# State-space output projection that carries the next mixture's norm and router inside it

**Profiler page.** How to read it: one execution, slowest core, us unless ns; L and a number is a source line. 1 busy time by engine, 2 the same in 40 slices (tenths; PEclk the granted TensorE clock), 3 DMA queues, 4 the chain that set the end, 5 groups by cost and what they waited for, 6 DMA issues and landing times. The chain is left out here.

```text
span 3899.5 us, 59710 instructions
## 1 busy us (share of the span) xinstructions
PE 3524.1 (90%) x23273; PEld 3010.9 (77%) x23273; DVE 1410.3 (36%) x2324; ACT 1195.8 (31%) x1948; POOL 1190.7 (31%) x772
## 2 busy tenths in 40 slices
PE   5989999996999999988999987797997499999996
PEld 3588888774999999968989983565554499999995
DVE  2256566635211111123014439786443511111112
ACT  3134444421222322232222220564212122222232
POOL 0100000002544445531110019695000155554442
PEclk8999999997999999989999998998998699999998
DMA  8110000138888888853122339655333388888885
GB/s 306 44 41 9 11 9 7 48 116 330 293 292 292 288 293 292 293 202 101 66 77 80 86 122 404 252 190 194 139 141 118 143 283 287 293 292 292 291 289 194
DMA packets 335442, 731.17 MB, mean 188 GB/s; under 512 B 24685, under 2 KB 82498, under 8 KB 316546
## 3 DMA queue, kind: packets, MB, share of 16 engines
q1 hardware_dynamic: 300016, 627.98, 44.3%
q0 software_dynamic: 25504, 73.15, 6.5%
q10 hardware_dynamic: 9842, 28.97, 1.9%
HBM read 631.07 MB, written 98.99 MB: 187 GB/s over the span
## 5 line engine op out<-in xcount | busy, mean ns | idle before, releaser
L1983 POOL TENSOR_TENSOR moe_wd_lo<-moe_wd,moe_wd_hi 128x2048 fp32r<-128x2048 f32 x128 | 575.5, 4526 | 22.6 <-ACT moe_wd_hi L2084 21.9
L2042 PE MATMUL banks<-moe_xT,mix_wg 128*128 128x144 f32 x4096 | 521.5, 287 | 3.4 <-DVE moe_xT L2121 1.8
L2042 PEld LDWEIGHTS banks<-moe_xT,mix_wg 128*128 128x128 f32 x4096 | 514.0, 191 | 6.7 <-issue 4.0
L2042 PE MATMUL banks<-moe_xT,mix_wu 128*128 128x144 f32 x4096 | 517.5, 286 | 0.0
L2042 PEld LDWEIGHTS banks<-moe_xT,mix_wu 128*128 128x128 f32 x4096 | 508.2, 190 | 0.0
L2146 DVE TENSOR_TENSOR moe_hid_p<-moe_sg,banks 128x96 f32<-128x96 f32 (+1 forms) x96 | 23.3, 243 | 933.6 <-ACT moe_sg L2100 933.6
L2084 ACT CAST moe_wd_hi<-moe_wd 128x2048 fp32r<-128x2048 f32 x128 | 236.5, 1897 | 35.6 <-DMA moe_wd<-in_moe_w_down 35.3
L99 PE MATMUL banks<-moe_wd_hi,moe_hid_hi 128*128 128x512 f32 x512 | 205.7, 402 | 0.0
L100 PE MATMUL banks<-moe_wd_lo,moe_hid_hi 128*128 128x512 f32 x512 | 202.6, 396 | 0.0
L101 PE MATMUL banks<-moe_wd_hi,moe_hid_lo 128*128 128x512 f32 x512 | 202.5, 395 | 0.0
L99 PE MATMUL banks<-h_hi,conv_w_hi 128*128 128x384 f32 x576 | 195.5, 339 | 6.8 <-DVE conv_w_lo L2581 6.8
(11 more groups left out here) (488 smaller groups left out, 7280.0 us busy)
## 6 DMA issues: line engine op xcount, KB each, us to landing
mix_wg<-in_moe_w_gate SPq DMA_DIRECT2D x64, 2048.0 KB, 7.9
mix_wu<-in_moe_w_up SPq DMA_DIRECT2D x64, 2048.0 KB, 13.0
moe_wd<-in_moe_w_down SPq DMA_DIRECT2D x64, 2048.0 KB, 18.7
d_hin<-states_h ACTq DMA_DIRECT2D x18, 1024.0 KB, 8.9
ssd_hin<-d_hin SPq DMA_DIRECT2D x18, 1024.0 KB, 7.9
topk_m_w<-in_w_mod SPq DMA_DIRECT2D x16, 1024.0 KB, 7.9
wo_whole<-in_w_mod SPq DMA_DIRECT2D x12, 1024.0 KB, 7.3
room<-d_xs SPq DMA_DIRECT2D x10, 1024.0 KB, 9.4
```

Of the source, the lines that this page charges most:

```text
L1983: pool.tensor_tensor(wd_lo[:, half, ks], wd[:, half, ks], wd_hi[:, half, ks].bitcast(F32), ALU.subtract).then_inc(dlo_ok, 1)
L2042: last = pe.matmul(PS[:, bank, CAP * (f - a):CAP * (f - a + 1)], w[:, f // 4, k, P * (f % 4):P * (f % 4) + P], xT[:, k, :], start=(k == 0) ...
```

**Timings so far.**

| | us |
|---|---|
| median of 3 runs (3907.41 to 3910.09) | 3909.94 |
| profiled execution, its own time | 3901.11 |
| its span in the trace | 3899.5 |

**Computes.**

```python
y = y_f + flip(y_b) + d_skip[:, None] * x            # scan outputs plus skip
y = y.reshape(bsz, l, D_INNER) * silu(z)             # gate, D_INNER = 2048
y = rms_norm(y, norm_g)
xs = xs + g1s * (y @ w_out)                          # residual, D_MODEL = 1024
h = rms_norm(xs, norm2_g[l]) * (1.0 + sc2s) + sh2s   # input of the mixture
aff = softmax(h @ w_router)                          # 16 experts
gates, idx = top_k(aff.T, cap)
...
```

**Change tried.**

`norm_router` and `project_out` are removed. `ssm_out` becomes one stage, unrolled over the nine blocks in the order 1, 8, 2 to 7, 0. It does what both did: for each block gate, turning, products, residual, then norm, router and logits of the block before, set between the products. Tiles of `ssm_outputs` stay allocated: chunk 8's outputs, rows and gate inputs are used where they lie, and block 1's rows and one piece of the weights are loaded while the last chunk is computed. The router no longer multiplies normed rows: it takes turned residual rows with weights that hold the gain, and the row's factor and shift are applied to the logits. The gate's rows are made between the products of the first block.

```diff
@@ ssm_outputs, block.sync: the last chunk's outputs are not stored @@
                     if more:
                         loads(n + 1, 1 - u)
-                    sp.wait_ge(y_ok, 4 * n + 5)
-                    sp.dma_start(g.y[bass.ds(n * P, P), :], y[:, u]).then_inc(y_out[u], 16)
+                        sp.wait_ge(y_ok, 4 * n + 5)
+                        sp.dma_start(g.y[bass.ds(n * P, P), :], y[:, u]).then_inc(y_out[u], 16)
                 chunks(sp, body)
-                sp.wait_ge(y_out[0], 16 * 5)
+                first = q.first_in
+                before = 4 * NB - 4
+                sp.wait_ge(off_mm, before)
+                sp.dma_start(hin[:, 1, 0], g.z[P:2 * P, :]).then_inc(first["z"], 16)
+                load_piece(sp, io["ssm_w_out"][0], (1, 4), hin[:, 1, 1].rearrange("p (k n) -> p k n", n=512), first["w"])
+                sp.wait_ge(yd_mm, before)
+                sp.dma_start(x[:, 1], g.xs[P:2 * P, :]).then_inc(first["xs"], 16)
                 sp.wait_ge(y_out[1], 16 * 4)
+                sp.dma_start(y[:, 1], g.y[P:2 * P, :]).then_inc(first["y"], 16)
+                sp.wait_ge(y_out[0], 16 * 4)
@@ ssm_out @@
+        y, xs, z, hin = q.ssd_y, q.ssd_x, q.ssd_hin[:, 1, 0], q.ssd_hin
+        late = [(1, 8), (1, 12)]
+        order = [1, NB - 1] + list(range(2, NB - 1)) + [0]
...
+            def _(sp):
+                load_x(0)
+                for p in late:
+                    load_piece(sp, w_dram, p, places[p], w_in[p])
+                route.load(sp)
+                for n in range(NB):
+                    if n + 1 < NB:
+                        sp.wait_ge(gt_ok, n + 1)
+                        sp.dma_start(z, g.z[rows(n + 1), :]).then_inc(z_in, 16)
+                    if n + 2 < NB:
+                        sp.wait_ge(ysq_ok, n + 1)
+                        sp.dma_start(xs[:, slot(n)], g.xs[rows(n + 2), :]).then_inc(xs_in[slot(n)], 16)
+                        sp.wait_ge(y_mm, 2 * n + 2)
+                        sp.dma_start(y[:, slot(n)], g.y[rows(n + 2), :]).then_inc(y_in[slot(n)], 16)
+                    if n:
+                        sp.wait_ge(xn_ok, n)
+                        sp.dma_start(g.normed[rows(n - 1), :], xn[:, (n - 1) % 2]).then_inc(kept[(n - 1) % 2], 16)
...
+            def _(pe):
+                def turn(n):
+                    pe.wait_ge(added, 2 * n + 2)
+                    if n:
+                        pe.wait_ge(xT_ok, n)
+                    for k in range(KD):
+                        last = pe.transpose(PS[:, 4 + k // 4, P * (k % 4):P * (k % 4) + P], x[:, n % 2, P * k:P * k + P], g.ident[:])
+                    last.then_inc(turned, 1)
+                def router(n):
+                    pe.wait_ge(xT_ok, n + 1)
+                    if n:
+                        pe.wait_ge(lgT_ok, n)
+                    for k in range(KD):
+                        c = 32 * (k % 4)
+                        last = pe.matmul(PS[c:c + 32, 6, 0:P], route.wr2[:, group(n), k], xT[:, k], start=(k < 4), stop=(k >= KD - 4))
+                    last.then_inc(routed, 1)
+                def logits(n):
+                    pe.wait_ge(lgT_ok, n + 1)
+                    if n:
+                        pe.wait_ge(lg_ok, n)
+                    pe.matmul(PS[:, 7, 0:NE], lgT[:], route.pick[:], start=True, stop=True).then_inc(rowed, 1)
...
+                turn_y(0)
+                products(0, 0, list(range(KS, KI)) + list(range(KS)), {})
+                pe.wait_ge(ya_ok, 1)
+                pe.wait_ge(y_lo_ok, 1)
+                gate_rows()
+                route.shift_products(pe, 2)
+                products(0, 1, list(range(KS, KI)) + list(range(KS)), {4: lambda: route.shift_rows(pe, 3), 8: lambda: turn_y(1)})
+                pe.wait_ge(route.b_ok, 1)
+                for n in range(1, NB):
+                    products(n, 0, range(KI), {6: lambda: turn(n - 1), 12: lambda: router(n - 1)})
+                    logits(n - 1)
+                    products(n, 1, range(KI), {6: lambda: turn_y(n + 1)} if n + 1 < NB else {})
+                turn(LAST)
+                router(LAST)
+                logits(LAST)
+                route.by_expert(pe)
...
+            def _(dve):
+                gate(0)
+                columns(0)
+                rest(0)
+                for j in range(2):
+                    dve.tensor_copy(yT[:, 1, 0:KD] if j else xT, g.modc[:, 1, 16:24, j:j + 1].to_broadcast([P, KD, P])).then_inc(gr_in, 1)
+                y_inverse(0)
+                route.weights(dve)
+                gate(1)
+                dve.wait_ge(gr_mm, 1)
+                dve.tensor_copy(gate_row.rearrange("p j (h n) -> p (j h) n", h=2), PS[:, 4:8, :]).then_inc(gr_ok, 1)
...
+                for n in range(NB):
+                    if n:
+                        residual(n - 1, 1)
+                        norm(n - 1)
+                        if n + 1 < NB:
+                            gate(n + 1)
+                        logits(n - 1)
+                    residual(n, 0)
+                    if n + 1 < NB:
+                        columns(n + 1)
+                        rest(n + 1)
+                        y_inverse(n + 1)
+                residual(LAST, 1)
+                norm(LAST)
+                logits(LAST)
+                route.differences(dve)
```

More of the change, by code:

```diff
@@ L378, in _ @@
                 mod.vector(dve, 1)
[L381 to L530, removed]
-                pe.transpose(PS[0:32, 2, 0:P], pr[:, 0], g.ident[:]).then_inc(pt, 1)
@@ L1198, in _ @@
                 turns(dve, body)
[L1201 to L1207, removed]
 class EarlyWeights:
@@ L1393, with __init__ @@
 class Routing:
-    def __init__(self, st, g, io, layer):
+    def __init__(self, st, g, io, layer, wr2=None):
         self.g, self.io, self.layer = g, io, layer
         self.wr = st.sb("wr", [P, KD, 32])
-        self.wr2 = st.sb("wr2", [P, 2, KD, 32])
+        self.wr2 = st.sb("wr2", [P, 2, KD, 32]) if wr2 is None else wr2
         self.pick = st.sb("pick", [P, NE])
@@ L2800, in ssm_outputs @@
         t2 = st.sb("t2", [P, 2, 512])
-        y = st.sb("y", [P, 2, DI])
+        y = q.ssd_y
         ld_c, ld_x = q.ld_c, q.ld_x
@@ L3174, in ssm_out, with rows_of, rows, col @@
-    project_out(nc, g, io, "wout", 1, KI, KS, io["ssm_w_out"][0], take, early)
+    KI, KS, KG = DI // P, 4, 4
+    with Stage(nc, "wout") as st:
+        early.ahead.end_in(st)
+        q.first.end_in(st)
+        w_dram = io["ssm_w_out"][0]
+        route = Routing(st, g, io, 1, q.wr2)
+        y, xs, z, hin = q.ssd_y, q.ssd_x, q.ssd_hin[:, 1, 0], q.ssd_hin
+        places = dict(early.places)
+        places[1, 4], places[1, 8], places[1, 12] = (hin[:, u, d].rearrange("p (k n) -> p k n", n=512) for u, d in ((1, 1), (0, 0), (0, 1)))
+        late = [(1, 8), (1, 12)]
+        w_in = dict(early.w_in)
+        w_in[1, 4] = q.first_in["w"]
+        for p in late:
+            w_in[p] = st.sem(f"w_in{p[1]}")
+        split = [(0, 0), (1, 0)]
+        w_hi, w_lo = st.sb("w_hi", [P, KS, D], F32R), st.sb("w_lo", [P, KS, D], F32R)
+        yT4 = st.sb("yT4", [P, KS, P])
+        yT = st.sb("yT", [P, 2, KI - KS, P])
+        y_hi, y_lo = (st.sb("yT" + half, [P, 2, KS, P], F32R) for half in ("_hi", "_lo"))
+        x = st.sb("x", [P, 2, D])
+        lgT = st.sb("lgT", [P, P])
+        def rows_of(tile):
+            return tile.rearrange("p k n -> p (k n)")
+        xn = rows_of(places[0, 0]).rearrange("p (u n) -> p u n", u=2)
+        t = rows_of(places[1, 0])[:, 0:D].rearrange("p (h n) -> p h n", h=2)
+        xT = q.ssd_bT[:].rearrange("p u k n -> p (u k) n")
+        junk = q.ssd_cT[:].rearrange("p u k n -> p (u k n)")
+        gate_row = q.gate_row
+        ssq, root, rstd = (st.sb(n, [P, NB]) for n in ("ssq", "root", "rstd"))
+        ysq, yroot, yrstd = (st.sb(n, [P, NB]) for n in ("ysq", "yroot", "yrstd"))
+        hi_ok, lo_ok = st.sem("hi_ok"), st.sem("lo_ok")
+        gr_in, gr_mm, gr_ok = st.sem("gr_in"), st.sem("gr_mm"), st.sem("gr_ok")
+        x_in, saved, kept, y_in, xs_in = ([st.sem(f"{n}{u}") for u in range(2)] for n in ("x_in", "saved", "kept", "y_in", "xs_in"))
+        z_in, xd_ok, xy_ok, gt_ok = st.sem("z_in"), st.sem("xd_ok"), st.sem("xy_ok"), st.sem("gt_ok")
+        y_mm, ya_ok, yd_ok, y_hi_ok, y_lo_ok = (st.sem(n) for n in ("y_mm", "ya_ok", "yd_ok", "y_hi_ok", "y_lo_ok"))
+        ysq_ok, yms, yrt, yrs = (st.sem(n) for n in ("ysq_ok", "yms", "yrt", "yrs"))
+        mm, gated, added = st.sem("mm"), st.sem("gated"), st.sem("added")
+        sq, ms, rt, rs, xn_ok = st.sem("sq"), st.sem("ms"), st.sem("rt"), st.sem("rs"), st.sem("xn_ok")
+        turned, xT_ok, routed, lgT_ok, rowed, lg_ok = (st.sem(n) for n in ("turned", "xT_ok", "routed", "lgT_ok", "rowed", "lg_ok"))
+        PS = g.PS
+        order = [1, NB - 1] + list(range(2, NB - 1)) + [0]
+        LAST = NB - 1
+        def rows(n):
+            return slice(P * order[n], P * order[n] + P)
+        def col(tile, n):
+            return tile[:, order[n]:order[n] + 1]
+        def group(n):
```

(251 more changed lines are left out.)

221 lines of the change are left out of this document (removed).

**Effect.** Run time went down by 1.3%.

The kernel took 3854.09 us (median of 4 runs, 3853.73 to 3857.24) beside 3909.27 us before (median of 4, 3907.41 to 3910.09): the ratio is 0.9866 with an interval of 0.9853 to 0.9878, so 48 to 57 us less. The profiled execution took 3854.4 us, its span is 3852.8 us; of before it was 3901.11 and 3899.5.

The account below looks back on a forecast made before the run. TensorE was taken to set the pace in the projection and to wait before and after it. The terms -18.5 - 53.5 + 29 gave -43 us; with 3 us left for waits, 3870 us was likeliest, range 3857 to 3886.

Parts of the forecast that it names:

- the head: Opening of the projection: block 1's rows lie ready, so products start near 2705 us, 18.5 us earlier.
- shorter tail: From the last residual add to the first top-8 search: 12 us remain of 65.6, so 53.5 us less.
- work added on TensorE: Between the projection's products: turning, router and logit passes 23 us, gate rows and shift 6 us; 29 us more.
- waits at the seams: In the projection stage: 3 us left for waiting, taken off the expected saving of 43 us.
- price of a router pass: In each of eight blocks: turning, router and logit passes at 110 ns each, 2.9 us a block, 23 us.
- gate rows and the shift: Now set between products: some 52 TensorE passes, 6 us more.
- The base: Whole kernel: the time of before, 3909.94 us, from which the forecast's savings were taken.
- The way to a slower end: Between products: chain of add to router stalls TensorE 6 us in each of eight blocks, about 3915 us; slower 0.03.

**Why the prediction was right in direction and too small.**

From the 3909.94 us of before the forecast took off two terms, an earlier first product (the head) and a shorter tail, which runs from the last residual add to the first search for top tokens, and it put on one, work added on TensorE. They came to 40 us less, 3870 us, with a range of 3857 to 3886. The kernel took 3854.1 us.

The main cause of the gain is the removed separate norm and router stage. It needed 65.6 us from the last residual add to the first search; with norm and router inside the projection 12.5 us remain, 53 us less. With that stage alone put back behind the new projection the kernel took 3894.9 us, 41 us more than the whole change's 3854.1, and that stretch was 68.5 us.

- **The tail was forecast at 53.5 us less.** Between the trace that the forecast was read from and the one after the change it was 53.1 us. A tail of the same form in layer 0's projection was a sound measure.
- **The work added on TensorE was forecast at 29 us, with 3 us for waits at the seams; the stretch from the first product to the last add grew by 20.0 us.** This step failed: the price of a router pass. The forecast took the 110 ns that one pass's weight load lasts as the price of a pass, and counted sixteen of them a block. But neighbouring passes overlap, since the program sends them to four column groups in turn (sets of 32 output partitions): sixteen took 0.57 us, 36 ns each. With all of them in one group the sixteen took 1.86 us, 116 ns each, the stretch of products grew from 272.4 to 285.1 us, and the kernel took 3868.1 us. That this is within 2 us of the forecast 3870 is in part chance, since other terms were off too. Turning, router and logits together took 1.6 us a block (0.88, 0.58 and 0.14) where 2.9 were forecast, 10 us less over eight blocks. The gate rows and the shift took 4.3 us (3.66, 0.24 and 0.36 from start to next start) where 6 were forecast. The other 3 us or so are no recorded wait; about half of them are delays, some 0.2 us a block, of the products on both sides of the router's passes, and the rest is not located. So the 3 us for the seams were about the right size.
- The row for the whole group of sixteen in layer 0 would have shown the overlap before the change was made: the passes start at 842.96 us and the next product at 843.54.
- The Trainium skill, page "TensorEngine Tiling (Array Packing)", section "Key Properties", says that different tiles can run weight loads and products in parallel. The trace agrees: the sixteen weight loads took 0.38 us in four groups and 1.67 us in one.
- **The head was forecast at 18.5 us less; it was 14.2.** The rows did lie ready, and gating began as the stage opened. But the gate's three VectorE operations took 11.1 us and not 6.9: GpSimd's 4.70 us subtraction for the weights started 0.38 us before the second of them, and that took 6.47 us instead of 2.29. With the subtraction moved behind the gate it took 2.29 us, and the first product came 4.2 us sooner after the gate's start. The forecast had priced the gate from a trace where GpSimd was idle beside it. The rest is small: its own terms add up to 2705.7 us and not 2705 (0.7 us), the stage opened 0.8 us later than estimated, and from gate to product it took 6.1 us and not 7.5.
- The Trainium skill, page "SBUF — State Buffer", section "SBUF: two separate sides", says that a VectorE operation with two SBUF inputs and a GpSimd operation that reads SBUF share ports, that the one that starts first has them for the whole instruction, and that the other is blocked. The trace agrees: VectorE's operation ended at 2700.92, 2.15 us after GpSimd's ended at 2698.77, and alone it takes 2.29 us.
- Not every VectorE operation is held up. In the kernel before a copy from TensorE's output banks (2702.19 to 2704.48 us) ran beside GpSimd's subtractions (2697.57 to 2706.56) and took 2.29 us, as long as the same copy took after the change with GpSimd idle.
- **The base was 3909.94 us, but the sizes came from an execution of 3901.11 us.** The three stretches sum to -14.2 + 20.0 - 53.1 = -47.2 us, in the same two traces whose spans differ by 46.7 us; the medians differ by 55.2 us (3909.27 to 3854.09), with 48 to 57 us as the interval of their ratio. A second trace of the kernel before, 5.6 us longer, had 3.6 us of that in the norm stage, where TensorE's mean granted clock was 0.58 and not 0.61 of full speed, so in that run the old tail was 56.7 us longer than the new one. Another 2.1 us of it lie ahead of the projection, where the change does nothing. The last 2 to 3 us are no more than the spread of the kernel before: ten later runs of it took 3901.05 to 3910.95 us with a median of 3906.57, which is 2.7 us below 3909.27.
- **The way to a slower end did not come.** The forecast had feared 6 us of stalls in each of eight blocks from the chain of add, norm, turning, copy and router. No wait of TensorE is recorded between the products: their half block, some 13 us, covers the chain. Norm and router inside made the stretch of products 16.2 us longer in all (272.4 beside 256.2 us with the stage apart), 2 us a block.

In sum, the forecast was 15.9 us too high. TensorE's added work and the seams, forecast at 32 us and measured at 20.0, make 12 of that; the blocked gate and the rest of the head took back 4.4 and the tail 0.4. The other 8.7 us are the base: 8.0 between the difference of the traces and that of the medians, and 0.7 between the first median of before and the later one. Neither of the two misses would have taken the time out of the range alone: without the base's it would have been about 3863 us, and without the added work's about 3866.

**What to carry to other kernels.**

Price a group of small products by the time from its first start to the next group's start, not by the length of one pass or one weight load: here a weight load lasted 110 ns, and a pass among neighbours in other column groups cost 36. Where a stage's products can hide another stage's chain of small steps, what is gained is that stage's reading back, barrier and half-idle engines, and it is read as the stretch from the last step of the one stage to the first step of what follows both. Before an operation of VectorE is put on the path, look at what GpSimd does in that moment. Before a sum is taken off a median, look whether the trace that it was read from is a run of that length: here 8 us lay between them.

**What the runs showed of the hardware that was not expected.**

FP32 router passes of 32 columns cost 36 ns each in four column groups and 116 ns each in one, both at a granted clock of 1.0; at 0.50, sixteen passes took 1.08 us in four groups and 2.78 us with one group at a time, though these shared no sum. A VectorE operation of two operands took 6.47 us beside a GpSimd operation of the same form and 2.29 us without it, while a copy from TensorE's output banks took 2.29 us with and without. And the same stage of the same kernel took 65.6 and 69.2 us in two executions: its 233 TensorE passes were busy for 36.5 and 39.7 us at mean granted clocks of 0.61 and 0.58.
